# A transformer block with 32 experts: weights in HBM in tile order instead of matrix order

## The diff under test

The host writes the weights to HBM in the order of the tiles: for each load an array [128, 2048], so that a partition's 8 KB lie together and the whole 1 MB is one stretch. The loads, their sizes, their order, their waits and the contents of SBUF stay as they were. The path for tokens beyond an expert's 32 slots, which the data does not take, gets six loads for three.

```diff
+def lay_out_dense(inputs):
+    ...
+    t = np.zeros((HALVES, P, HALF), np.float32)
+    for m in range(HALVES):
+        name, part = STREAM[m // 2], m % 2
+        if name in ("out_lru", "out_attn"):
+            row = CT * (name == "out_attn")
+            block = columns("w_out", 512 * part)[:, row:row + CT, :]
+        elif name in BY_COLUMNS:
+            block = columns(*source[name])[:, :, 256 * part:256 * part + 256]
+        else:
+            block = columns(*source[name])[:, CT * part:CT * part + CT, :]
+        t[m] = block.reshape(P, HALF)
+    return t
+
+def lay_out_experts(inputs):
+    gate_up = np.asarray(inputs["w_gate_up"])[0].reshape(EXPERTS, 2, 2, 2, P, 2 * FF).transpose(0, 1, 2, 4, 3, 5)
+    down = np.asarray(inputs["w_down"])[0].reshape(EXPERTS, 2, 2, P, D).transpose(0, 1, 3, 2, 4)
+    return {"in_w_gate_up": np.ascontiguousarray(gate_up).reshape(EXPERTS, 2, 2, P, HALF),
+            "in_w_down": np.ascontiguousarray(down).reshape(EXPERTS, 2, P, HALF)}
...
         def half_source(m):
-            name, part = STREAM[m // 2], m % 2
-            if name in ("out_lru", "out_attn"):
-                row = CT * (name == "out_attn")
-                return columns(w_out, 512 * part)[:, row:row + CT, :]
-            if name in BY_COLUMNS:
-                return SOURCE[name][:, :, 256 * part:256 * part + 256]
-            return SOURCE[name][:, CT * part:CT * part + CT, :]
+            return dense[m].rearrange("p (c n) -> p c n", c=chunks_of(m))
...
                 u = EXPERT_UNITS[j][part]
-                if part < 2:
-                    src = w_gate_up[0, e].rearrange("(two c p) n -> two p c n", p=P, two=2)[part]
-                else:
-                    src = w_down[0, e].rearrange("(c p) n -> p c n", p=P)
+                src = w_gate_up[e, part] if part < 2 else w_down[e]
                 for side in sides:
-                    c = slice(CT // 2 * side, CT // 2 * side + CT // 2)
-                    sp.dma_start(unit(u).rearrange("p (c n) -> p c n", c=CT)[:, c], src[:, c]
-                                 ).then_inc(loaded[u][side], 16)
+                    sp.dma_start(unit(u)[:, HALF * side:HALF * side + HALF], src[side]).then_inc(loaded[u][side], 16)
```

More of the change, by code:

```diff
@@ L116, in lay_out_params, with columns @@
     return np.concatenate([np.asarray(inputs[name]).reshape(n, P) for name, (_, n) in PARAMS.items()]).T
+def lay_out_dense(inputs):
+    def columns(name, a):
+        return np.asarray(inputs[name])[0].reshape(KC, P, -1).transpose(1, 0, 2)[:, :, a:a + 512]
+    source = {"x_lru": ("w_in", 0), "g_lru": ("w_in", 512), "q": ("w_in", 1024), "k": ("w_in", 1536), "v": ("w_in", 2048),
+              "xk0": ("w_xkv", 0), "xk1": ("w_xkv", 512), "xv0": ("w_xkv", 1024), "xv1": ("w_xkv", 1536),
+              "xq0": ("w_xq", 0), "xq1": ("w_xq", 512), "xo0": ("w_xo", 0), "xo1": ("w_xo", 512)}
+    t = np.zeros((HALVES, P, HALF), np.float32)
[15 more added lines that the diff above has]
+            "in_w_down": np.ascontiguousarray(down).reshape(EXPERTS, 2, P, HALF)}
 def lay_out_late(inputs):
@@ L169, with block_kernel @@
 READS_IN_A = list(_reads)
-def block_kernel(nc, x, mem, w_in, w_out, w_xq, w_xkv, w_xo, w_gate_up, w_down, norm_final, early, late, out):
+def block_kernel(nc, x, mem, dense, w_gate_up, w_down, norm_final, early, late, out):
     with ExitStack() as ctx:
@@ L301, in block_kernel @@
         out_d = out[0].rearrange("(h p) d -> p h d", p=P)
-        def columns(w, a):
-            return w[0].rearrange("(c p) n -> p c n", p=P)[:, :, a:a + 512]
         def half_source(m):
-            name, part = STREAM[m // 2], m % 2
-            if name in ("out_lru", "out_attn"):
-                row = CT * (name == "out_attn")
-                return columns(w_out, 512 * part)[:, row:row + CT, :]
-            if name in BY_COLUMNS:
-                return SOURCE[name][:, :, 256 * part:256 * part + 256]
-            return SOURCE[name][:, CT * part:CT * part + CT, :]
[L315 to L322, removed]
+            return dense[m].rearrange("p (c n) -> p c n", c=chunks_of(m))
         loaded = [[sem(f"loaded{u}_{side}") for side in range(2)] for u in range(UNITS)]
@@ L502, in _ @@
                     for part in range(2):
-                        sp.dma_start(ov_gu_w[part], w_gate_up[0, e].rearrange("(two c p) n -> two p c n", p=P, two=2)[part]
-                                     ).then_inc(ov_loaded, 16)
-                    sp.dma_start(ov_down_w, w_down[0, e].rearrange("(c p) n -> p c n", p=P)).then_inc(ov_loaded, 16)
+                        for side in range(2):
+                            sp.dma_start(ov_gu_w[part][:, 2 * side:2 * side + 2].rearrange("p c n -> p (c n)"),
+                                         w_gate_up[e, part, side]).then_inc(ov_loaded, 16)
+                    for side in range(2):
+                        sp.dma_start(ov_down_w[:, 2 * side:2 * side + 2].rearrange("p c n -> p (c n)"),
+                                     w_down[e, side]).then_inc(ov_loaded, 16)
             for h in range(NH):
@@ L849, in _ @@
                 with pe.Fori(0, EXPERTS) as e:
-                    pe.wait_ge(ov_loaded, 48 * e + 48)
+                    pe.wait_ge(ov_loaded, 96 * e + 96)
                     for h in range(NH):
@@ L1601, in _ @@
                                            ALU.mult, ALU.mult).then_inc(final_out, 1)
-_WEIGHTS = ["w_in", "w_out", "w_xq", "w_xkv", "w_xo", "w_gate_up", "w_down", "norm_final"]
 def kernel(**inputs):
@@ L1611 @@
     nc = bacc.Bacc("TRN2", target_bir_lowering=False, num_devices=1, dynamic_dma_scratch_size=1024)
-    arrays = {f"in_{name}": np.ascontiguousarray(inputs[name]) for name in ["x", "mem"] + _WEIGHTS}
+    arrays = {f"in_{name}": np.ascontiguousarray(inputs[name]) for name in ["x", "mem"]}
+    arrays["in_dense"] = lay_out_dense(inputs)
+    arrays |= lay_out_experts(inputs)
+    arrays["in_norm_final"] = np.ascontiguousarray(inputs["norm_final"])
     arrays["in_early"] = np.ascontiguousarray(np.concatenate([constants(), lay_out_params(inputs)], axis=1))
```

## What the kernel has to compute

```python
def reference(x, mem, ...):
    h = x
    h = h + hybrid_mixer(rms_norm(h, norm_mix), w_in, ..., w_out)            # LRU and attention, w_in 1024 x 2560
    h = h + memory_cross_attention(rms_norm(h, norm_cross), mem, norm_mem, w_xq, w_xkv, w_xo)
    h = h + hier_moe(rms_norm(h, norm_ffn), router weights, w_gate_up, w_down)  # 32 experts, top 2
    return rms_norm(h, norm_final)

def expert_block(e, xb):                  # w_gate_up[e] 1024 x 1024, w_down[e] 512 x 1024
    gate, up = jnp.split(xb @ w_gate_up[e], 2, axis=-1)
    return (jax.nn.silu(gate) * up) @ w_down[e]
```

## The kernel as it stood

| | before |
|---|---|
| median of 3 runs | 689.82 us (687.18 to 691.67) |
| span of the profiled execution | 689.8 us |
| TensorE busy | 551.7 us (80%) |
| VectorE busy | 225.3 us (33%) |
| ScalarE busy | 168.8 us (24%) |
| moved by DMA | 237.85 MB, mean 345 GB/s |
| DMA packets | 75941 |

### One profiled run, no edit

The page is one execution under the profiler, slowest core; times in us unless marked ns, Lnnn a source line. Parts: engine busy times, 40 slices in busy tenths (PEclk is TensorE's granted clock), DMA queues, the critical chain, the costliest instruction groups (busy, mean ns, idle before and its releaser), DMA issues.

```text
span 689.8 us, 11578 instructions
## 1 busy us (share of the span) xinstructions
PE 551.7 (80%) x4768; PEld 346.0 (50%) x4768; DVE 225.3 (33%) x425; ACT 168.8 (24%) x325; POOL 40.1 (6%) x25
## 2 busy tenths in 40 slices
PE   3979999999999887868668767867777686767764
PEld 3968999789888644535224322522342252224221
DVE  3795888664653521222001110210120120112002
ACT  6557585463441111110000010010000000100002
POOL 2022351200000000000000000000000000000000
PEclk9989999999999999999657855976795587679557
DMA  9846743497579889999999999999999999999993
GB/s 326 289 152 211 259 152 112 156 376 265 197 293 381 313 341 409 409 410 410 410 409 409 410 410 410 409 409 410 410 410 408 410 410 410 409 409 410 410 410 139
DMA packets 75941, 237.85 MB, mean 345 GB/s; under 512 B 3728, under 2 KB 16144, under 8 KB 75920
## 3 DMA queue, kind: packets, MB, share of 16 engines
q1 hardware_dynamic: 75920, 237.56, 88.7%
HBM read 236.49 MB, written 1.05 MB: 344 GB/s over the span
## 4 chain that ended last, share of the span: by engine, by line
SPq 54%; PE 30%; issue 4%; DVE 4%; DMA 3%; POOL 1%; ACT 0%; DVEq 0%; POOLq 0%
SPq L433 53%; PE psum L562 12%; PE psum L548 8%; DMA ring<-in_w_gate_up 3%; DVE work L1259 1%; PE psum L797 1%; PE psum L822 1%; PE psum L696 1%; PE psum L719 1%; PE psum L531 1%; DVE split_w L1181 1%; PE psum L745 1%; PE psum L781 1%; POOL stat L1106 1%; PE psum L591 1%
## 5 line engine op out<-in xcount | busy, mean ns | idle before, releaser
L797 PE MATMUL psum<-ring,xg 128*32 128x256 f32 x2048 | 166.5, 468 | 61.6 <-DMA ring<-in_w_gate_up 61.0
L797 PEld LDWEIGHTS psum<-ring,xg 128*32 128x32 f32 x2048 | 66.5, 126 | 154.5 <-DMA ring<-in_w_gate_up 110.5
L562 PE MATMUL psum<-split_w,split_act 128*128 128x512 f32 x432 | 104.6, 400 | 5.4 <-DVE split_w L1181 4.2
L822 PE MATMUL psum<-ring,small 128*32 128x256 f32 x1024 | 91.6, 519 | 12.9 <-ACT small L885 11.7
L562 PEld LDWEIGHTS psum<-split_w,split_act 128*128 128x128 f32 x432 | 82.1, 192 | 23.5 <-DVE split_w L1181 4.6
L1548 DVE SCALAR_TENSOR_TENSOR small<-small,psum 128x128 f32<-128x128 f32 x32 | 9.2, 288 | 202.7 <-ACT small L1070 202.7
L1070 ACT ACTIVATE small<-psum 128x128 f32<-128x128 f32 x32 | 8.9, 277 | 268.9 <-PE psum L797 268.9
L548 PE MATMUL psum<-split_act,split_w 128*128 128x256 f32 x576 | 70.1, 284 | 1.4 <-DVE split_act L1194 1.4
L885 ACT ACTIVATE split_w<-landing 128x2048 fp32r<-128x2048 f32 x30 | 57.3, 1914 | 56.5 <-PE psum L562 32.8
L548 PEld LDWEIGHTS psum<-split_act,split_w 128*128 128x128 f32 x576 | 69.5, 192 | 2.1 <-DVE split_w L1215 1.7
L1181 DVE TENSOR_TENSOR split_w<-landing,split_w 128x2048 fp32r<-128x2048 f32 x25 | 58.9, 2360 | 29.3 <-ACT split_w L885 29.3
(11 more groups left out here) (169 smaller groups left out, 348.3 us busy)
## 6 DMA issues: line engine op xcount, KB each, us to landing
ring<-in_w_gate_up SPq DMA_DIRECT2D x128, 1024.0 KB, 18.3
ring<-in_w_down SPq DMA_DIRECT2D x64, 1024.0 KB, 18.4
landing<-in_w_in SPq DMA_DIRECT2D x10, 1024.0 KB, 9.2
landing<-in_w_xkv SPq DMA_DIRECT2D x8, 1024.0 KB, 6.3
landing<-in_w_out SPq DMA_DIRECT2D x4, 1024.0 KB, 6.8
landing<-in_w_xq SPq DMA_DIRECT2D x4, 1024.0 KB, 5.3
landing<-in_w_xo SPq DMA_DIRECT2D x4, 1024.0 KB, 5.1
res<-in_x SPq DMA_DIRECT2D x2, 512.0 KB, 3.8
```

The source lines that it names most:

```text
L562: i = mm(b, src[t][:, k0 + k, P * h:P * h + P], w[a][:, k, :], start=first and k == 0 and n == 0, stop=last and k == CT - 1 and n == 2)
L797: i = mm(half[SLOTS * strip:SLOTS * strip + SLOTS], xg[:, CT * part + k, SLOTS * j:SLOTS * j + SLOTS], w[:, k, :, P * strip:P * strip + P] ...
L822: i = mm(bank(HY)[SLOTS * strip:SLOTS * strip + SLOTS, 0:256], hidT[:, SLOTS * k:SLOTS * k + SLOTS], w[:, k, 256 * strip:256 * strip + 256 ...
```

## Timing with the edit

The edit saved 1.4% of the run time.

The kernel after takes 681.42 us (median of 4 runs, 676.49 to 682.00), the kernel before 689.93 us (median of 4, 687.18 to 691.67). The ratio is 0.9857 with a 95% interval of 0.9814 to 0.9899: faster by 1.4%. The profiled executions have spans of 679.1 and 689.8 us.

The account below looks back on a forecast made before the run. The prediction took the DMA stream to bound the kernel from about 250 to 671 us. Its sum was 689.8 - 0.5 (first dense loads) - 9 (stream) = 680 us; it forecast 681 us, range 671 to 690.

Parts of the forecast that it names:

- What bounds the kernel: From about 250 to 671 us: bound by the DMA stream, engines full at 410 GB/s; TensorE has room for 2 to 4% faster.
- The price of a packet: From the saturated stretch at 10 to 30 us: 4 to 12 ns fixed per packet, so 8 KB packets run at 415 to 426 GB/s.
- The saving in the stream: In the 420 us of saturated stream: 5 to 16 us less, in the middle about 9.
- The first dense loads: Before about 250 us, where TensorE is full: quicker dense loads change little, 0.5 us taken for the first ones.
- The tail behind the last landing: After the stream's last landing: the 18 us of compute stay.
- The total: Whole kernel: 689.8 - 0.5 - 9 = 680 us as the sum, 681 us as the forecast, 671 to 690.
- The rival that long contiguous reads meet in HBM: Expert stream falls to 387 GB/s, 420 us becoming 445, for 714 us; no own chance, slower by over 1% had 0.10.
- the one in which 8 KB still travel as 4 KB packets: Expert loads: 8 KB rows still go as 4 KB packets, leaving 689 us; no own chance, within 1% had 0.38.

## Looking back

### Why the prediction was right, and where a term was off

The main cause of the measured outcome: from about 245 us on the kernel waits for its stream of expert weights, and the DMA engines are full; packets of 8 KB in place of 4 KB raised the stream from 410 to 422 GB/s, so the stretch from the first expert to the last gate and up matmuls shrank from 426.2 to 414.3 us. With the experts' new order of bytes kept and their packets cut back to 4 KB, the rate was 410 GB/s and the time 690.04 us, that of before (690.82 us on the same chip).

- What bounds the kernel: predicted the expert stream from about 250 us on, with TensorE having room. Held: TensorE was busy 70% of the time from 400 to 500 us after the change, and up to the last gate and up matmuls the whole gain in rate became time.
- The price of a packet: predicted from a saturated early stretch in which rows of 1 to 4 KB are mixed, 4 to 12 ns beside the bytes (the first if they were all 1 KB, the second if 2 KB), and thus 415 to 426 GB/s. Measured 422 GB/s. Sixteen engines at 410 GB/s take 4096 x 16 / 410 = 159.8 ns for 4 KB, at 422 GB/s 310.6 ns for 8 KB; the line through both has 9.1 ns at zero bytes and gives 84.5 ns for 2 KB; with packets of 2 KB the stream ran at 387 GB/s, which is 84.7 ns. So the range held, and only because it was wide: a mixed stretch could not say which packet it measured.
- The saving in the stream: predicted 9 us, measured 12 us, both in the end of the stream (675.6 to 663.4 us) and in the stretch from the first expert to the last (426.2 to 414.3 us). This term was too small by a quarter. The 420 us of full stream that it was worked out for were not at fault: at 422 GB/s they save 11.9 us. The prediction's own range was 5 to 16 us, whose middle is 10.5 us and not the 9 us taken, and the packet cost more than the middle of its range.
- The first dense loads: predicted 0.5 us. Mis-sized: TensorE reaches the first expert 0.1 us earlier. With the dense weights read as before and only the experts in tile order the kernel took 680.28 us, as fast as with both. The dense loads wait for their places: SyncE waited 117.8 us for VectorE's splits before and 118.8 us after, from 50 to 100 us the stream moved 197 GB/s in both, and the busy share of the DMA engines fell from 0.58 to 0.51.
- The tail behind the last landing: predicted unchanged. In the profiled execution its last four matmuls took 3.77 us for 1.97 at half the clock, which took 1.8 us of the 12. At the same 422 GB/s they took 1.97 us with a load's rows interleaved by 16 KB and 3.77 us with the experts alone in tile order, so the rate of the stream does not decide it; with one trace of each kernel the cause stays open.
- The total: the sum gave 680 us, the forecast 681 without a reason for the difference, and 681.42 was measured. The agreement to half a microsecond is luck: a stream term 3 us too small stood against a tail 1.8 us longer in the profiled execution and a spread of runs of one kernel (676.49 to 682.00) that no term held. The profiled executions differ by 10.7 us and the medians by 8.5 us.
- The rival that long contiguous reads meet in HBM and slow the stream to 387 GB/s did not come, nor the one in which 8 KB still travel as 4 KB packets: the profile counts 5264 packets under 8 KB left of 75920.

The Trainium skill, in its page DMA: Bandwidth & Descriptors, section Where 436 GB/s comes from, puts the ceiling of the 16 ports into SBUF at 435.2 GB/s. The slope of the measured line, 150.8 ns for 4096 bytes more in each of 16 engines, is 435 GB/s, which agrees. Packets longer than 8 KB, which no run here tried, could by this slope bring at most 3% more than 422 GB/s, an estimate; the page's ceiling gives the same estimate.

### What to carry to other kernels

When the DMA engines are full, count the packets: here each cost about 9 ns beside its bytes on its engine, so going from 4 to 8 KB gave 3% of rate, and from 4 to 2 KB took 5.6%. Only the stage that waits for the stream turned this into time; in the stage whose loads wait for their buffers the same edit only lengthened the idle time of the DMA engines. If the host may lay out weights, what counts is that the longest run per partition lies together; that the whole load is one stretch made no difference here.

### What else the runs showed

TensorE's granted clock differed between kernels with the same stream and the same time: 0.70 from 400 to 500 us in the kernel before, 0.80 in the one with tile order and gaps, both with 4 KB packets at 410 GB/s. Behind a full stream this cost nothing. Where TensorE sets the pace it did cost: 1.8 us in the last matmuls (3.77 us for 1.97), and 2.5 us in 36 matmuls just ahead of the first expert (7.88 us with packets of 2 KB, 5.43 us in the kernel before).

Executions also differ in the dense stage, and the dense layout does not explain it. The window from 40 to 50 us of the kernel after, then of the one with 4 KB packets in tile order, whose dense loads are the same:

```profile
40.00:50.00 10.00, 5.92 (x24) 4.56 (x23) 9.96 (x11) 3.87 (x4) 4.88 (x1) 0.85 0.09 15
```

```profile
40.00:50.00 10.00, 10.00 (x46) 8.29 (x45) 8.36 (x12) 4.73 (x4) 5.49 (x1) 1.00 0.43 146
```

In the first TensorE idles for 4 us and its clock falls to 0.85; it is through the first expert's gate and up matmuls at 245.0 us, the second at 240.6 us. The timelines of VectorE and GpSimd show where the 4 us come from, again the kernel after first:

```profile
36.83 9.42 DVE L1269 SCALAR_TENSOR_TENSOR work<-work,ctab 128x256 f32<-128x256 f32 x12
41.08 4.88 POOL L1122 TENSOR_TENSOR split_w<-landing,split_w 128x2048 fp32r<-128x2048 f32 x1 [16.47 <-ACT split_w L895]
48.50 3.78 PE L572 MATMUL psum<-split_w,split_act 128*128 128x512 f32 x8 [4.08 <-DVE split_w L1191]
```

```profile
35.64 5.09 DVE L1274 SCALAR_TENSOR_TENSOR work<-work,ctab 128x256 f32<-128x256 f32 x12
41.92 5.49 POOL L1127 TENSOR_TENSOR split_w<-landing,split_w 128x2048 fp32r<-128x2048 f32 x1 [18.50 <-ACT split_w L900]
```

The same twelve VectorE instructions take 9.42 us in one and 5.09 us in the other. In the first, GpSimd's split begins while they still run, and one of them takes 4.81 us where the others take 0.48; VectorE's next split, for which TensorE waits, comes over 4 us later for it. In the second the twelve are done before GpSimd begins. All six traces divide in this way: the kernel before, the kernel after and the one with 2 KB packets have the overlap and one instruction of 4.8 us, the ones with 4 KB packets in tile order, with interleaved loads and with the experts alone in tile order have neither. That the overlap lengthens the instruction is thus a reading of six traces and was not tested by a run of its own; which comes first in an execution is a matter of about 1 us, and what decides it stays open.

Such 4.4 us are of the size of the spread between runs of one kernel (5.5 us for the four of the kernel after) and half as large as the gain: single runs of the kernels before and after lie 5 to 15 us apart.
